# A decoder layer on one core: SyncE waits for each conv tile to land before it issues the next load

## The chip, the core and the metric

The kernel runs on one core of a Trainium2 chip. The metric is the device time of one launch in microseconds; times of single stretches come from one profiled execution, counted from the first instruction of its span.

## What is computed

One layer of a hybrid decoder, float32, for two groups that share the weights: 512 prompt tokens, and 8 sequences of 8 sample tokens (576 tokens in all, width 1024). Cut to what matters here:

```python
mod = silu(c) @ w_ada + b_ada                      # 6 x 1024 values per sequence
h = rmsnorm(x, norm_pre1) * (1 + sc1) + sh1
proj = h @ w_in                                    # bg, cg, ua, q, k, v, r, lr, ga, gb
...
conv_out = causal_dwconv(cg * ua, conv_buf, conv_w, conv_b)
y_a = bg * conv_out
o, gla_state_new = gla_recurrence(q, k, v, log_a, gla_state)
...
merged = sigmoid(ga) * y_a + sigmoid(gb) * y_b
x = x + g1 * rmsnorm(merged @ w_out, norm_post1)
h2 = rmsnorm(x, norm_pre2) * (1 + sc2) + sh2
a, gt = split(h2 @ w_up, 2)
f = (gelu(causal_dwconv(a, ffn_buf, ffn_conv_w, ffn_conv_b)) * gt) @ w_down
x = x + g2 * rmsnorm(f, norm_post2)
```

## The kernel before, in words

The weights are cut into 138 tiles of 128 x 1024 floats (512 KB). Each tile goes through the same four steps on four engines:

1. SyncE (SP) issues its load from HBM into a raw buffer (`load_raw`, line 575). Most tiles of `w_in` are 128 columns wide and are loaded as eight DMAs of 128 x 128 floats (64 KB each, line 586). All eight add to one semaphore, so a tile has landed when that semaphore has counted the eighth.
2. ScalarE (ACT) waits for the landing and rounds the tile to `w_hi` (`high`, line 806; the copy is line 827).
3. GpSimd (POOL) subtracts `w_hi` from the raw tile and writes the rest to `w_lo` (`low`, line 759, line 761).
4. TensorE (PE) multiplies with both parts (`channel_tile`, matmuls at line 1546): three products, 48 matmuls for a tile of 128 columns.

Each engine has its own program, written out by hand, and runs it strictly in order; the engines meet at semaphores only. What an engine waits for holds up all that stands behind it in its own program.

**The conv stage** has 32 tiles, here called conv tile 0 to 31 (`TILE_C1 + i` in the code). Eight groups of channels j take four tiles each: the two factors of the conv's input, its gate, and the merge gate (columns `cg`, `ua`, `bg`, `ga`). Four raw buffers serve them by turns: `raw[0]`, `raw[1]`, `raw_c[2]`, `raw_c[3]`. SP may load tile i once POOL has finished tile i - 4 (`raw_free`, line 304, a wait on `w_lo_done`), and ACT may round tile i once PE has finished the tile four before it, since `w_hi` and `w_lo` have four buffers each.

Between the conv tiles two other jobs are woven into the same stage:

- **The remaining columns of `w_ada`** come as 32 loads of 512 KB (`load_ada`, line 594, DMA at line 599) into four buffers. PE uses them in pairs (`ada_pair`, line 1669, matmuls at line 1678), one pair behind every second conv tile. SP may issue a pair of loads only when PE has used the pair two before it (semaphore `ada_mm`).
- **The scores of the gated linear attention**, level by level, one level for each j. ACT raises the decays to exponentials (`qd_exp`, line 361, and `kd_exp`, line 375), DVE multiplies them by q and k (`dve_level`, line 450; lines 462 and 466), and PE multiplies them in `score_item` (line 1621, matmuls at line 1651), ahead of the second tile of the next j. In ACT's program the exponentials of a level stand behind the rounding of that j's second tile.

SP's program for the stage, before the change:

```python
for n in (TILE_C1, TILE_C1 + 1):
    load_c1(n)
for i in range(4, 4 * KT):
    load_c1(TILE_C1 + i)
    if i >= 6 and i % 2 == 0:
        load_ada(i - 2)
        load_ada(i - 1)
load_ada(4 * KT - 2)
load_ada(4 * KT - 1)
```

Conv tiles 2 and 3 are loaded earlier, among the tiles of v. After the loop SP loads the first tiles of the next stage, and then, behind a wait for the last score, the sample states (`load_state`).

Of the kernel before, what the change touches and what calls it, by code (L numbers as in the profile page):

```python
# [66 lines left out]
TILE_C1 = TILE_V + 8  # L67
# [26 lines left out]
def layer_program(nc, a):  # L94
# [126 lines left out]
    def S(name):  # L221

        if name not in sems:
            sems[name] = nc.alloc_semaphore(name)
        return sems[name]
# [3 lines left out]
    def in_cols(c0):  # L229
        return w_in[:, c0:c0 + P].rearrange("(k p) c -> p k c", p=P)  # L230
# [69 lines left out]
    def raw_landed(n):  # L300

        return landed_at[n]
# [256 lines left out]
    def h2_shift(dve, x):  # L559
        _, dst, _, add = h2_views(MIXED[x])  # L560
        dve.wait_ge(S("h2_mul"), x + 1)
        dve.tensor_tensor(dst, dst, add, ALU.add).then_inc(S("h2_done"), 1)
# [8 lines left out]
    with nc.Block() as block:  # L571

        @block.sync
        def _(sp):
            def load_raw(n, src):

                if raw_free(n) > 0:
                    sp.wait_ge(S("w_lo_done"), raw_free(n))
                dst = raw_tile(n)[:, :]
                if len(src.shape) == 3:  # L580
                    dst = dst.rearrange("p (k c) -> p k c", k=src.shape[1])
                if in_blocks(n) == 1:
                    sp.dma_start(dst, src).then_inc(S(raw_name(n)), 16)
                else:
                    for i in range(KT):
                        sp.dma_start(dst[:, i, :], src[:, i, :]).then_inc(S(raw_name(n)), 16)  # L586
# [3 lines left out]
            def load_c1(n):  # L590
                i = n - TILE_C1
                load_raw(n, in_cols((IN_CG, IN_UA, IN_BG, IN_GA)[i % 4] + P * (i // 4)))

            def load_ada(x):

                if x >= 4:
                    sp.wait_ge(S("ada_mm"), (x - 4) // 2 + 1)
                c0 = 2 * D + 512 * (x // 4)
                sp.dma_start(k2(ada_raw[x % 4]), ada_v[x % 4, :, :, c0:c0 + 512]).then_inc(S(f"ada_raw_in{x % 4}"), 16)
# [7 lines left out]
            for name in ("b_ada", "norm_pre1", "norm_post1", "norm_pre2", "norm_post2"):  # L607
                n = a[name].shape[1] // P
# [10 lines left out]
            for i in range(3):  # L619
                n = min(P, 352 - P * i)  # L620
# [30 lines left out]

            for n in (TILE_C1, TILE_C1 + 1):
                load_c1(n)
            for i in range(4, 4 * KT):
                load_c1(TILE_C1 + i)
                if i >= 6 and i % 2 == 0:
                    load_ada(i - 2)
                    load_ada(i - 1)
# [56 lines left out]
            for i in range(3):  # L715
                n = min(P, 352 - P * i)
# [88 lines left out]
        def _(act):  # L805
# [222 lines left out]
            def ffn_up(i):  # L1028
                for e in range(2):
                    n = TILE_UP + 2 * e  # L1030
                    high(n + 3, i)
                    act.wait_ge(S("ring_free"), i * 4 + freed(n))
                    if e == 1 or not isinstance(i, int) or i > 0:
                        act.wait_ge(S("ftail_done"), i * 4 + 2 * e)
                    for src, dst, _, _ in conv_pieces(2 * e, ext, 2, TS + 2, 2):
                        act.activation(dst, src, ACT.Copy).then_inc(S("a_done"), 1)  # L1036
                    high(n + 4, i)
                    act.wait_ge(S("fconv"), i * 6 + (3 * e + 3))
                    act.activation(cv[:, :], cv[:, :], ACT.Gelu_apprx_tanh).then_inc(S("gelu_done"), 1)  # L1039
                    act.wait_ge(S("f_done"), i * 6 + (3 * e + 3))  # L1040
                    act.activation(row(f_hi, i * 2 + e), buf_b[:, 0:SEQ], ACT.Copy).then_inc(S("f_hi_done"), 1)
                    act.activation(row(f_smp, i * 2 + e)[:, 0:64], buf_b[:, SEQ:T], ACT.Copy).then_inc(S("f_hi_done"), 1)
# [924 lines left out]
```

## Time and profile before

| | us |
|---|---|
| median of 3 runs | 1036.38 |
| lowest and highest of them | 1033.21 and 1036.59 |
| the profiled execution, its own time | 1031.13 |
| its span, first to last instruction | 1029.4 |
| PE busy | 1004.1 |
| PE's weight loads busy (beside the matmuls) | 909.4 |
| DVE, ACT, POOL busy | 458.1, 368.2, 352.2 |

The conv stage runs on PE from about 152 us to 391 us. A busy PE means that matmuls follow on each other with no gap, not that the array is at its peak. Idle time of the other engines costs nothing as long as PE finds its operands in time. The DMA queue's own instructions (SPq) count as issue, not as busy time; the time from the issue of a DMA to its landing is shown apart.

### The profile page before, as it was taken

The page shows a single profiled execution, that of the slowest core. Times are in us where ns is not written, and L with a number is a line of the kernel's source. Part 1 is how long each engine was busy: PE and PEld are TensorE (multiplying, and loading weights), DVE is VectorE, ACT ScalarE, POOL GpSimd, SP SyncE. Part 2 cuts the span into 40 slices and gives each one's busy share as a digit, 9 for nine tenths or more (in the row PEclk, how much of TensorE's full clock was granted, in tenths as well). Part 3 has the DMA queues.
Part 4 walks back from the last instruction along what each step waited for, and adds up shares of the span by engine and source line. Part 5 has one row for each costly group of instructions (what it writes and reads, how often), then busy time and mean ns, then how long its engine had stood idle before and what let it go on. Part 6 is the DMA issues. An engine that isn't in the chain of part 4 may idle for free.

```text
span 1029.4 us, 19196 instructions
## 1 busy us (share of the span) xinstructions
PE 1004.1 (98%) x7823; PEld 909.4 (88%) x7823; DVE 458.1 (45%) x664; ACT 368.2 (36%) x556; POOL 352.2 (34%) x174
## 2 busy tenths in 40 slices
PE   7799999999999999999999989999999999999997
PEld 5499889999999999989988779999999999888886
DVE  2410204575666554534556767545544445300204
ACT  4433532233434342544443434333333333212212
POOL 2033433242433333233342034333344333333330
PEclk9999999999999999999999989999999999999999
DMA  9658333756664566545354023322222222222212
GB/s 347 173 81 200 106 87 85 142 96 143 176 161 119 134 159 96 135 105 120 103 160 143 1 79 93 95 82 82 82 82 82 82 82 89 74 82 82 84 69 92
DMA packets 143858, 115.33 MB, mean 112 GB/s; under 512 B 11098, under 2 KB 123506, under 8 KB 142770
## 3 DMA queue, kind: packets, MB, share of 16 engines
q1 hardware_dynamic: 143697, 114.38, 42.1%
q8 instruction: 48, 0.79, 0.3%
q14 instruction: 17, 0.13, 0.0%
q10 hardware_dynamic: 96, 0.04, 0.0%
HBM read 107.02 MB, written 7.35 MB: 111 GB/s over the span
## 4 chain that ended last, share of the span: by engine, by line
PE 92%; SPq 3%; DVE 3%; ACT 1%; issue 1%; DMA 0%; DVEq 0%; ACTq 0%
PE pair L1546 60%; PE pair L1598 16%; PE pair L1873 4%; SPq L586 2%; PE pair L1678 1%; PE pair L1651 1%; PE pair L1533 1%; PE pair L1773 1%; SPq L624 1%; PE pair L1590 1%; PE pair L1741 1%; PE pair L1730 1%; PE pair L1591 1%; PE pair L1592 1%; PE pair L1589 1%; SPq L626 1%
## 5 line engine op out<-in xcount | busy, mean ns | idle before, releaser
L761 POOL TENSOR_TENSOR w_lo<-raw,w_hi 128x1024 fp32r<-128x1024 f32 x108 | 263.5, 2441 | 493.9 <-ACT w_hi L827 493.8
L1546 PE MATMUL pair<-h_hi,w_hi 128*128 128x288 f32 x1568 | 346.3, 299 | 1.8 <-DVE h_lo L568 1.8
L1546 PE MATMUL pair<-h_hi,w_lo 128*128 128x288 f32 x1568 | 340.0, 295 | 0.0
L1546 PE MATMUL pair<-h_lo,w_hi 128*128 128x288 f32 x1568 | 339.7, 295 | 0.0
L1546 PEld LDWEIGHTS pair<-h_hi,w_hi 128*128 128x128 f32 x1568 | 253.7, 189 | 19.6 <-issue 16.0
L1546 PEld LDWEIGHTS pair<-h_hi,w_lo 128*128 128x128 f32 x1568 | 254.1, 189 | 0.0
L1546 PEld LDWEIGHTS pair<-h_lo,w_hi 128*128 128x128 f32 x1568 | 254.0, 189 | 0.0
L827 ACT ACTIVATE w_hi<-raw 128x1024 fp32r<-128x1024 f32 x110 | 116.1, 1058 | 173.9 <-PE pair L1592 98.8
L761 POOL TENSOR_TENSOR w_lo<-raw_c,w_hi 128x1024 fp32r<-128x1024 f32 x24 | 66.8, 2786 | 130.9 <-ACT w_hi L827 130.9
L441 DVE SCALAR_TENSOR_TENSOR cv<-ext,ffp,cv 128x592 f32<-128x592 f32 x44 | 83.0, 1886 | 5.7 <-DVE cv L438 3.0
L1598 PE MATMUL pair<-w_hi,f_hi 128*128 128x512 f32 x176 | 68.8, 391 | 0.0
L1598 PE MATMUL pair<-w_lo,f_hi 128*128 128x512 f32 x176 | 68.7, 390 | 0.0
L1598 PE MATMUL pair<-w_hi,f_lo 128*128 128x512 f32 x176 | 68.5, 389 | 0.0
L438 DVE TENSOR_SCALAR cv<-ext,ffp 128x592 f32<-128x592 f32 x22 | 15.1, 687 | 83.0 <-ACT ext L1036 83.0
L1039 ACT ACTIVATE cv<-cv 128x592 f32<-128x592 f32 x22 | 15.4, 700 | 89.5 <-DVE cv L441 89.5
L1036 ACT ACTIVATE ext<-pair 128x288 f32<-128x288 f32 (+2 forms) x66 | 17.1, 333 | 64.3 <-PE pair L1546 64.3
L1598 PEld LDWEIGHTS pair<-w_hi,f_lo 128*128 128x128 f32 x176 | 33.1, 188 | 7.0
L1598 PEld LDWEIGHTS pair<-w_hi,f_hi 128*128 128x128 f32 x176 | 33.0, 188 | 7.1
L1598 PEld LDWEIGHTS pair<-w_lo,f_hi 128*128 128x128 f32 x176 | 33.1, 188 | 6.8
L827 ACT ACTIVATE w_hi<-raw_c 128x1024 fp32r<-128x1024 f32 x24 | 25.2, 1055 | 29.1 <-PE pair L1546 12.9
L1414 DVE TENSOR_TENSOR y_half<-pair,smp_low 64x512 f32<-64x512 f32 x1 | 0.7, 683 | 63.5 <-ACT smp_low L1067 63.5
L1391 DVE TENSOR_TENSOR buf_b<-pair,cv 128x288 f32<-128x288 f32 (+2 forms) x66 | 19.5, 351 | 15.0 <-ACT cv L1039 15.0
(305 smaller groups left out, 1144.0 us busy)
## 6 DMA issues: line engine op xcount, KB each, us to landing
raw<-in_w_up SPq DMA_DIRECT2D x44, 512.0 KB, 3.8
raw<-in_w_in SPq DMA_DIRECT2D x256, 64.0 KB, 3.2
raw_c<-in_w_ada SPq DMA_DIRECT2D x32, 512.0 KB, 5.4
raw_c<-in_w_in SPq DMA_DIRECT2D x192, 64.0 KB, 4.1
raw<-in_w_down SPq DMA_DIRECT2D x22, 512.0 KB, 3.4
ada_first<-in_w_ada SPq DMA_DIRECT2D x8, 1024.0 KB, 13.9
raw<-in_w_in SPq DMA_DIRECT2D x8, 512.0 KB, 5.3
s_in<-in_state_gla SPq DMA_DIRECT2D x8, 512.0 KB, 5.9
```

The lines of the kernel that those rows point to most:

```text
L438: dve.tensor_scalar(dst[:, :], src[:, 2:EXT], w[2], b, ALU.mult, ALU.add).then_inc(S(name), 1)
L441: dve.scalar_tensor_tensor(dst[:, :], src[:, tap:tap + CONV], w[tap], dst[:, :], ALU.mult, ALU.add) \
L586: sp.dma_start(dst[:, i, :], src[:, i, :]).then_inc(S(raw_name(n)), 16)
L624: sp.dma_start(ada_first[:, i, :], w_ada[P * i:P * i + P, 0:2 * D]).then_inc(S(f"ada_in{i}"), 16)
L761: pool.tensor_tensor(lo, raw_tile(n)[:, :], hi.bitcast(F32), ALU.subtract).then_inc(S("w_lo_done"), 1)
L827: act.activation(dst, raw_tile(n)[:, :], ACT.Copy).then_inc(S("w_hi_done"), 1)
L1036: act.activation(dst, src, ACT.Copy).then_inc(S("a_done"), 1)
L1039: act.activation(cv[:, :], cv[:, :], ACT.Gelu_apprx_tanh).then_inc(S("gelu_done"), 1)
L1391: dve.tensor_tensor(piece(buf_b, lo, hi), src, cvp, ALU.mult).then_inc(S("f_done"), 1)
L1546: ins = pe.matmul(bank[pair][:, half, 0:HALF], w[:, i, :], x[:, i, HALF * half:HALF * half + HALF], start=i == 0 and p == 0, stop=i == KT ...
L1598: ins = pe.matmul(one_bank(banks[t])[0:m, :], x, w[:, i, :], start=first and i == 0 and p == 0, stop=last and i == 1 and p == 2)
L1873: ins = pe.matmul(bank[wo_pair(x)][0:n, c, :], xx, w[:, 512 * c:512 * c + 512], start=y == 0 and p == 0, stop=y == KT - 1 and p == len(pas ...
```

## The change

Inside the loop SP now waits, after it has issued the eight DMAs of a conv tile, until that tile's semaphore has counted them all. Only then does it go on, to the next tile or to the next pair of `w_ada` loads. That makes 28 waits, for conv tiles 4 to 31. `raw_landed` (line 300) gives the name and the count, the same as ACT waits for. No load, no buffer and no other engine's program is changed.

```diff
             for n in (TILE_C1, TILE_C1 + 1):
                 load_c1(n)
+            def wait_landed(n):
+
+                name, count = raw_landed(n)
+                sp.wait_ge(S(name), count)
+
             for i in range(4, 4 * KT):
                 load_c1(TILE_C1 + i)
+                wait_landed(TILE_C1 + i)
                 if i >= 6 and i % 2 == 0:
                     load_ada(i - 2)
                     load_ada(i - 1)
```

In SP's program the new waits stand on the first instruction behind each tile. Here is one round, a pair of `w_ada` loads, two conv tiles and the start of the next pair, before (raw_49 and raw_50 are `raw[0]` and `raw[1]`, raw_c_82 and raw_c_83 are `raw_c[2]` and `raw_c[3]`; raw_c_80, 81, 84 and 85 are the four buffers of `w_ada`):

```order
L599 DMA raw_c_80<-in_w_ada 128x2x512 [waits ada_mm]
L599 DMA raw_c_81<-in_w_ada 128x2x512 [waits ada_mm]
L586 DMA raw_c_83<-in_w_in 128x128 [waits w_lo_done]
L586 DMA raw_c_83<-in_w_in 128x128 x7
L586 DMA raw_49<-in_w_in 128x128 [waits w_lo_done]
L586 DMA raw_49<-in_w_in 128x128 x7
L599 DMA raw_c_84<-in_w_ada 128x2x512 [waits ada_mm]
```

The same place in SP's program, changed:

```order
L599 DMA raw_c_80<-in_w_ada 128x2x512 [waits ada_mm,raw_c_in2]
L599 DMA raw_c_81<-in_w_ada 128x2x512 [waits ada_mm]
L586 DMA raw_c_83<-in_w_in 128x128 [waits w_lo_done]
L586 DMA raw_c_83<-in_w_in 128x128 x7
L586 DMA raw_49<-in_w_in 128x128 [waits w_lo_done,raw_c_in3]
L586 DMA raw_49<-in_w_in 128x128 x7
L599 DMA raw_c_84<-in_w_ada 128x2x512 [waits ada_mm,raw_in0]
```

The order of the loads is the same. The tile that follows a pair of `w_ada` loads (raw_c_83) still starts right behind them; the second tile (raw_49) now waits for the first, and the next pair of `w_ada` loads for the second.

## Rows read from the trace of the kernel before

**Rows 1.** Busy time of each engine and granted clock, conv stage.
```profile
core 0: us, PE busy (x) PEld busy (x) DVE busy (x) ACT busy (x) POOL busy (x), PEclk, DMA share, GB/s
152.00:391.00 239.00, 238.98 (x2845) 221.21 (x2847) 144.21 (x168) 86.40 (x80) 82.54 (x31) 1.00 0.59 136
```

**Rows 2.** Waits of SP's queue, 160 to 365 us: total us, times, longest.
```profile
SPq L599 <- PE pair L1678: 62.7, 10, 13.8
```

**Rows 3.** Timeline of SP, conv stage: start us, us.
```profile
166.83 0.89 SPq L599 DMA_DIRECT2D raw_c<-in_w_ada  x2
...
302.50 1.40 SPq L599 DMA_DIRECT2D raw_c<-in_w_ada  x2
303.94 3.99 SPq L586 DMA_DIRECT2D raw<-in_w_in  x8
307.97 3.86 SPq L586 DMA_DIRECT2D raw_c<-in_w_in  x8
...
333.12 5.16 SPq L586 DMA_DIRECT2D raw<-in_w_in  x8
...
348.77 3.79 SPq L586 DMA_DIRECT2D raw_c<-in_w_in  x8
...
361.71 0.89 SPq L599 DMA_DIRECT2D raw_c<-in_w_ada  x2
```

**Rows 4.** Eighth DMAs of conv tiles 25, 29, 31: KB, us from issue to landing.
```profile
raw<-in_w_in SPq DMA_DIRECT2D x1, 64.0 KB, 2.7
...
raw<-in_w_in SPq DMA_DIRECT2D x1, 64.0 KB, 4.7
...
raw_c<-in_w_in SPq DMA_DIRECT2D x1, 64.0 KB, 4.5
```

**Rows 5.** Timeline of SP: issue of conv tile 6, with nothing ahead.
```profile
149.41 3.65 SPq L586 DMA_DIRECT2D raw_c<-in_w_in  x8
```

**Rows 6.** Eighth DMAs of conv tiles 0, 4, 6: issue to landing.
```profile
raw<-in_w_in SPq DMA_DIRECT2D x1, 64.0 KB, 2.0
...
raw<-in_w_in SPq DMA_DIRECT2D x1, 64.0 KB, 3.7
...
raw_c<-in_w_in SPq DMA_DIRECT2D x1, 64.0 KB, 3.4
```

**Rows 7.** DMAs issued in 206:256, then 290:360: KB, median us to landing.
```profile
raw_c<-in_w_in SPq DMA_DIRECT2D x16, 64.0 KB, 9.1
...
raw_c<-in_w_in SPq DMA_DIRECT2D x40, 64.0 KB, 3.9
```

**Rows 8.** Timeline of SP: a tile of q, then conv tiles 13 and 14.
```profile
67.58 3.65 SPq L586 DMA_DIRECT2D raw<-in_w_in  x8
...
213.22 6.04 SPq L586 DMA_DIRECT2D raw<-in_w_in  x8
219.31 8.98 SPq L586 DMA_DIRECT2D raw_c<-in_w_in  x8
```

**Rows 9.** Eighth DMAs of those three tiles: issue to landing.
```profile
raw<-in_w_in SPq DMA_DIRECT2D x1, 64.0 KB, 10.2
...
raw<-in_w_in SPq DMA_DIRECT2D x1, 64.0 KB, 9.9
...
raw_c<-in_w_in SPq DMA_DIRECT2D x1, 64.0 KB, 13.9
```

**Rows 10.** Timeline of ACT behind conv tile 25: start us, us.
```profile
316.40 1.06 ACT L827 ACTIVATE w_hi<-raw 128x1024 fp32r<-128x1024 f32 x1 [5.71 <-PE pair L1546]
317.47 1.28 ACT L373 ACT_TABLE_LOAD   x1
318.77 1.06 ACT L373 ACTIVATE qd<-pre 128x1024 f32<-128x1024 f32 x1
319.73 1.90 ACT L378 ACTIVATE kd<-suf 128x2048 f32<-128x2048 f32 x1
```

**Rows 11.** Timeline of DVE: the product with k at that level.
```profile
326.52 4.48 DVE L466 TENSOR_TENSOR kd<-kd,k 128x2048 f32<-128x2048 f32 x1
```

**Rows 12.** Timeline of PE: the scores of that level, ahead of conv tile 25.
```profile
338.66 0.70 PE L1651 MATMUL pair<-qd,kd 128*32 128x32 f32 x32
```

## The prediction

> **What bounds the kernel now.** I read the stage that the change touches first. In the conv stage PE is busy for 238.98 of 239.00 us at the full granted clock [rows 1]. So nothing that SP does there can make PE faster; it can only make PE wait. The question is how far the loads run ahead of PE, and how much of that lead the new waits use up.
>
> SP's own waits come next [rows 2]. Its largest wait in the stage is for PE's use of `w_ada` (line 1678): 62.7 us in 10 waits. SP has time to spare, and what holds it back is PE, which frees one pair of `w_ada` buffers behind every second conv tile. How long such a round lasts is read from SP's timeline [rows 3]: a pair of `w_ada` loads starts at 166.83 and another, 13 rounds later, at 361.71, so a round lasts 194.88 / 13 = 14.99 us. What SP does in one round stands there too: the `w_ada` pair takes about 1 us (0.89 to 1.40), a first tile 3.99 us, a second tile 3.86 us. That is about 9 us of issuing in a round of 15. The landings are overlapped with it and cost SP nothing.
>
> **The change part by part.** It removes and moves nothing; it adds 28 waits on SP. Behind each wait stand the next conv tile or the next pair of `w_ada` loads, and behind those, on ACT, POOL and PE, all that uses them. A wait costs what is left of the landing when the eighth DMA is issued. So a round of SP becomes: 1 us for `w_ada`, plus the first tile from its first issue to its landing, plus the same for the second.
>
> *The first tile*, behind a pair of `w_ada` loads: start to landing is the start of the eighth issue (7/8 of the issue time) plus its landing. Three cases [rows 3, 4]: 3.99 x 7/8 + 2.7 = 6.2 us, 5.16 x 7/8 + 4.7 = 9.2 us, 3.79 x 7/8 + 4.5 = 7.8 us. Mean 7.7 us.
>
> *The second tile* will have nothing ahead of it, since the first has landed. The nearest rows are those of tiles at the start of the stage, where the queue was empty [rows 5, 6]: 3.65 x 7/8 = 3.2 us to the eighth issue, and 2.0, 3.7 or 3.4 us for it to land. That makes 5.2 to 6.9 us, mean 6.2 us.
>
> *A calm round* is then 1.0 + 7.7 + 6.2 = 14.9 us, against PE's 14.99. That is a tie: SP's 6 us of spare time are gone, but it falls no further behind. By the shortest rows the round is 12.4 us and SP still waits for PE; by the longest it is 17.1 us and SP loses 2.1 us a round. I take the mean, as the rows lie on both sides of it, and keep both ends.
>
> *A slow round.* The landings are not always so quick. From 206 to 256 us the median of a 64 KB DMA was 9.1 us, from 290 to 360 us it was 3.9 us [rows 7]. In the slow stretch conv tile 13, behind a pair of `w_ada` loads, took 6.04 x 7/8 + 9.9 = 15.2 us, and conv tile 14 landed at 227.2 + 13.9 = 241.1, which is 12.4 us after tile 13 (218.8 + 9.9 = 228.7) [rows 8, 9]. One may think that the queue's own depth made this: several tiles were under way. But a tile of q, issued at 67.58 with the landing of the tile before it nearly done, took 3.65 x 7/8 + 10.2 = 13.4 us all the same [rows 8, 9]. So I expect slow stretches with one tile under way as well. A slow round is 1 + 15 + 13 = 29 us, 14 us over PE's. A stretch of 50 us holds 50 / 29 = 1.7 such rounds: SP falls 1.7 x 14 = 24 us behind.
>
> *How far SP may fall behind.* A late tile is late for three users, and I looked for the one with the least time. PE itself needs the tile after `w_hi` and `w_lo`. `w_ada` is used two rounds (30 us) after SP may load it. The tightest I find is ACT's order: the exponentials of the next score level stand behind the rounding of a group's second tile. If conv tile 25 lands at L, then 1.06 (rounding), 1.28 (table), 1.06 and 1.90 us (exponentials) [rows 10] and 4.48 us for DVE's product [rows 11] follow, 9.8 us in all, before PE can do the scores, which it did at 338.66 [rows 12]. So L may be 328.9. With SP just keeping up, L is 302.50 + 1.0 + 7.7 = 311.2. SP may be 17.7 us late.
>
> *The sum.* One slow stretch, as this trace shows it: 24 us behind, less 17.7 that nothing waits for, is 6.3 us of PE waiting. The calm rounds add nothing by the mean. The changed wait instructions themselves add no issue. Against the profiled execution's own time this is 1031.1 + 6.3 = 1037.4 us. The median of the runs, 1036.4, lies 5.3 us above that execution, so for a median I say **1043 us**. A change under 0.3% (3.1 us) can't be told from none here.
>
> *What comes after.* If SP leaves the stage late, the first tiles of the next stage and the sample states are late next. They stand behind the same loop without waits of the new kind, so SP issues them back to back and catches up; I cost this at nothing beyond the delay above. If that cover is gone, the same 17 us of lead is what would be missing there, and it would add a few us, inside the range.
>
> **A rule against the sum.** The slow rows [rows 7 to 9] are what makes the forecast; the rule to weigh is on what a landing costs under load. The Trainium skill (DMA: Bandwidth & Descriptors, Latency and other measured facts) says that HBM's access latency is the larger part of a DMA's fixed cost, and that a lighter load makes that cost smaller. By it the changed kernel, with one tile under way at a time, would see short landings only, and the sum would be nothing. The row of the q tile speaks against it; no row shows the conv stage itself at such a light load. It is the first rival below.
>
> **The rivals.**
>
> *Not slower: the lead absorbs it.* If landings stay short because never more than one tile and one `w_ada` pair are under way, no slow stretch arises. A round is then 12.4 to 14.9 us, SP is never late by 17.7 us, and the time stays at 1036.4. For it: PE has no gap in the stage and SP spends 62.7 us waiting for PE [rows 1, 2]. The same holds if there is a slow stretch but a shorter one: below 17.7 / 14 = 1.3 slow rounds, some 37 us, PE sees nothing. Half of the new waits, those ahead of `w_ada`, can also be met already when SP comes to its wait for PE. Chance 0.37.
>
> *Much slower: every round is longer than PE's.* By the longest calm rows, 17.1 us, SP loses 2.1 us in each of 13 rounds, 27 us, and with the slow stretch 24 + 22 (in the other 10.5 or so rounds) = 46 us; less 17.7 that is 10 to 28 us. Two slow stretches instead of one give 48 - 17.7 = 30 us. For it: SP has no other work to shorten. Against it: two of three calm rows are shorter. Time 1046 to 1066, most likely near 1056. Chance 0.14, counting what lies above 15 us.
>
> *Faster.* A quieter queue could quicken landings, but PE has no wait in the stage to lose [rows 1]. Time 1033 at best, by the scatter of the runs. Chance 0.04.
>
> **How the numbers follow.** The forecast, PE waiting for between 3 and 15 us, has 0.45; its own range is 1039 to 1051. To hold 8 in 10 the range must take in the absorbed case (0.37) and the lower part of the much slower one: 1034 to 1058. Slower by over 0.3% is 0.45 + 0.14 = 0.59, the same 0.37, faster 0.04.
>
> **What would show it.** SP's wait for PE (line 1678) should shrink from 62.7 us to under 20, with waits for landings of its own tiles in its place, some 3 us each in calm rounds and 10 in slow ones. ACT should wait more for landings in the conv stage. The first gap on PE should stand ahead of a score (line 1651) or a `w_ada` pair (line 1678) of the later groups, not ahead of the first tiles. The forecast is wrong if PE stays without a gap in the stage, or if rounds without a slow stretch already last longer than 16 us on SP.

## The result, and the profile after

The changed kernel takes **1052.05 us** (median of 6 runs, 1048.40 to 1055.56) against 1036.49 us for the kernel before (6 runs, 1030.77 to 1039.37): a ratio of 1.0154 [1.0124, 1.0184], 15.6 us slower. The forecast was 1043 us in a range from 1034 to 1058, slower with a chance of 0.59. The sign holds, and so does this wide range; the forecast's own range, 1039 to 1051, does not, and the loss is more than twice the 6.6 us that were forecast. The profiled execution of the changed kernel took 1051.49 us, with a span of 1049.8. Lines of the program behind the edit are 6 higher than before: PE's conv matmuls stand at L1552 (L1546), the scores at L1657 (L1651), the `w_ada` pairs at L1684 (L1678).

First the length of the stage, by PE's `w_ada` matmuls, which begin 14 us into it and end with it (least, median and greatest ns of one, then first and last us). Before:

```profile
L1678 PE MATMUL pair<-raw_c,c_wide x128: 589/593/617, 165.7 to 391.4; 128*32 128x512 f32 x128
```

After:

```profile
L1684 PE MATMUL pair<-raw_c,c_wide x128: 589/592/617, 166.8 to 408.6; 128*32 128x512 f32 x128
```

225.7 us became 241.8: **16.1 us** were lost here, which is as much as the whole difference of the medians. The waits of PE from 120 to 580 us (us in total, times, longest) say where:

```profile
PE pair L1657 <- DVE mod L505: 9.4, 1, 9.4
PE pair L1684 <- DMA raw_c<-in_w_ada: 1.8, 1, 1.8
PE pair L1657 <- DVE score L500: 1.7, 1, 1.7
```

PE had no gap in the stage before [rows 1]; now it has three, at 265.71, 274.77 and 284.21 us, 12.9 us in all. (A fourth wait, of 1.3 us far behind the stage, is the same in both kernels.) SP's waits from 160 to 405 us, where it had waited 62.7 us for PE [rows 2] and 6.2 us for POOL:

```profile
SPq L586 <- DMA raw<-in_w_in: 29.6, 6, 9.2
SPq L586 <- DMA raw_c<-in_w_in: 28.4, 6, 8.7
SPq L599 <- DMA raw_c<-in_w_in: 26.2, 7, 8.5
SPq L599 <- DMA raw<-in_w_in: 20.1, 6, 7.8
SPq L597 <- PE pair L1684: 15.0, 2, 12.6
SPq L599 <- PE pair L1684: 0.5, 1, 0.5
```

SP now waits 104 us for landings, in 25 waits, and only 15.5 us for PE. What that does to its rounds is in SP's timeline (start us, us; compare [rows 3, 8]):

```profile
168.01 0.89 SPq L599 DMA_DIRECT2D raw_c<-in_w_ada  x2
...
176.72 3.65 SPq L586 DMA_DIRECT2D raw<-in_w_in  x8
184.18 1.83 SPq L599 DMA_DIRECT2D raw_c<-in_w_ada  x2
...
201.54 2.29 SPq L599 DMA_DIRECT2D raw_c<-in_w_ada  x2
...
225.17 3.79 SPq L586 DMA_DIRECT2D raw<-in_w_in  x8
238.24 3.65 SPq L586 DMA_DIRECT2D raw_c<-in_w_in  x8
...
271.26 0.89 SPq L599 DMA_DIRECT2D raw_c<-in_w_ada  x2
...
363.44 0.89 SPq L599 DMA_DIRECT2D raw_c<-in_w_ada  x2
```

From one pair of `w_ada` loads to the next, a round took 16.2 us and 17.4 us ahead of the slow tiles. The three rounds that hold conv tiles 12 to 15 took 69.7 us (201.54 to 271.26), the next six 92.2 us, 15.4 each. PE's pace is 14.99 [rows 3], so SP never catches up. Tile 13, issued at 225.17, held SP for 13.1 us.

The chain of waits ahead of the long gap, followed back from the scores at 293.61 (start us, us):

```profile
275.56 5.80 DMA raw<-in_w_in
...
282.46 1.28 ACT L373
283.75 1.06 ACT qd L373
...
286.65 2.29 DVE kd L466
288.94 1.15 DVE suf L479
290.11 1.53 DVE pre L481
...
293.28 0.19 DVE mod L505
...
293.61 1.05 PE pair L1657 x64
294.66 8.93 PE pair L1552 x48
```

It begins with the landing of conv tile 17, the second tile of its group, and runs through ACT's rounding and exponentials to DVE, as the prediction drew it. Behind the product (L466), however, come three more steps: two sums (L479, L481) and the sum into `mod` (L505, in `take_mod`), for which the scores wait as well. The last row shows a price that was not in the forecast: tile 17's 48 matmuls took 8.93 us, where those of tile 21, which also follow on scores, took 6.57 (its row in the chain):

```profile
326.69 6.57 PE pair L1552 x48
```

Three stretches of the stage (columns as in [rows 1]) show why:

```profile
152.00:287.00 135.00, 128.73 (x1558) 118.33 (x1556) 61.11 (x84) 41.13 (x39) 38.39 (x15) 1.00 0.49 98
287.00:300.00 13.00, 6.39 (x87) 6.39 (x88) 8.46 (x8) 4.59 (x5) 3.46 (x2) 0.50 0.45 137
300.00:408.00 108.00, 107.83 (x1186) 99.91 (x1188) 62.07 (x77) 41.44 (x37) 37.59 (x15) 1.00 0.57 146
```

Between 287 and 300 us the granted clock was 0.50, the 1.2 GHz level, after PE had stood still; behind it the clock was 1.00 again.

### The profile page after: what moved, and what is told of

It is laid out like the page before. It is cut to its first block, busy times and chain, and to the rows that moved or that the text cites. A ratio compares the mean times of both kernels' runs of the same rounds, so it can differ in the third digit from the quotient of the medians.

```text
span 1049.8 us, 19224 instructions
## 1 busy us (share of the span) xinstructions
PE 1010.8 (96%) x7823; PEld 915.5 (87%) x7823; DVE 449.3 (43%) x664; ACT 368.6 (35%) x556; POOL 349.3 (33%) x174
## 4 chain that ended last, share of the span: by engine, by line
PE 80%; DMA 8%; SPq 5%; DVE 3%; ACT 2%; issue 1%; DVEq 0%; ACTq 0%
PE pair L1552 50%; PE pair L1604 16%; PE pair L1879 4%; DMA raw<-in_w_in 4%; SPq L586 3%; DMA raw_c<-in_w_in 3%; DMA ada_first<-in_w_ada 2%; PE pair L1539 1%; PE pair L1684 1%; PE pair L1779 1%; SPq L599 1%; PE pair L1657 1%; PE pair L1596 1%; PE pair L1747 1%; PE pair L1736 1%
## 5 line engine op out<-in xcount | busy, mean ns | idle before, releaser
L1552 PE MATMUL pair<-h_hi,w_hi 128*128 128x288 f32 x1568 | 348.2, 300 | 1.8 <-DVE h_lo L568 1.8
L1552 PE MATMUL pair<-h_hi,w_lo 128*128 128x288 f32 x1568 | 341.6, 296 | 0.0
L1552 PE MATMUL pair<-h_lo,w_hi 128*128 128x288 f32 x1568 | 341.4, 296 | 0.0
L1552 PEld LDWEIGHTS pair<-h_hi,w_hi 128*128 128x128 f32 x1568 | 254.7, 189 | 19.6 <-issue 16.4
L1552 PEld LDWEIGHTS pair<-h_lo,w_hi 128*128 128x128 f32 x1568 | 255.0, 189 | 0.0
L1552 PEld LDWEIGHTS pair<-h_hi,w_lo 128*128 128x128 f32 x1568 | 254.8, 189 | 0.0
L833 ACT ACTIVATE w_hi<-raw 128x1024 fp32r<-128x1024 f32 x110 | 116.2, 1058 | 215.9 <-DMA raw<-in_w_in 105.9
L767 POOL TENSOR_TENSOR w_lo<-raw_c,w_hi 128x1024 fp32r<-128x1024 f32 x24 | 64.2, 2676 | 134.6 <-ACT w_hi L833 134.6
L438 DVE TENSOR_SCALAR cv<-ext,ffp 128x592 f32<-128x592 f32 x22 | 14.9, 678 | 87.7 <-ACT ext L1042 87.7
L1045 ACT ACTIVATE cv<-cv 128x592 f32<-128x592 f32 x22 | 15.4, 699 | 89.3 <-DVE cv L441 89.3
L1042 ACT ACTIVATE ext<-pair 128x288 f32<-128x288 f32 (+2 forms) x66 | 17.1, 332 | 69.1 <-PE pair L1552 69.1
L1206 DVE TENSOR_TENSOR ext<-pair,buf_a 128x288 f32<-128x288 f32 (+2 forms) x24 | 7.1, 351 | 49.1 <-PE pair L1552 39.4
```

The costliest lines, as they stand in the source:

```text
L438: dve.tensor_scalar(dst[:, :], src[:, 2:EXT], w[2], b, ALU.mult, ALU.add).then_inc(S(name), 1)
L767: pool.tensor_tensor(lo, raw_tile(n)[:, :], hi.bitcast(F32), ALU.subtract).then_inc(S("w_lo_done"), 1)
L833: act.activation(dst, raw_tile(n)[:, :], ACT.Copy).then_inc(S("w_hi_done"), 1)
L1552: ins = pe.matmul(bank[pair][:, half, 0:HALF], w[:, i, :], x[:, i, HALF * half:HALF * half + HALF], start=i == 0 and p == 0, stop=i == KT ...
```

## The experiments

The question was what makes conv tiles 12 to 15 slow, since they carry most of the loss, and what the rest of the loss hangs on. Theory A: their *addresses* do; the channels of group 3 lie in columns 384 to 511 of each block of 1024 columns of `w_in`. Theory B: the moment of the launch does, whatever the addresses. Theory C: no tile counts for more than another, and all 28 waits cost alike. Stage lengths below are from the first to the last `w_ada` matmul, as above.

**Other columns for group 3**, in the changed kernel (e1) and in the one before (e8):

```diff
-load_raw(n, in_cols((IN_CG, IN_UA, IN_BG, IN_GA)[i % 4] + P * (i // 4)))
+load_raw(n, in_cols((IN_CG, IN_UA, IN_BG, IN_GA)[i % 4] + P * (4 if i // 4 == 3 else i // 4)))
```

> The changed kernel, but the four tiles of conv group 3 are read from the columns of group 4 (so group 3's outputs hold group 4's numbers; shapes, bytes and waits are the same). Theory A, the slow landings belong to the addresses of group 3's columns: the first-to-last landing of tiles 12 to 15 falls from 8 to 10 us to 4 to 6 us, SP is at most some 12 us late, less than the 16 us that nothing waits for, PE has no gap in the conv stage, and the time is that of the kernel before, ratio 0.997 to 1.003. Theory B, they belong to the moment (what the other engines do between 205 and 265 us): nothing changes, ratio 1.012 to 1.018. Theory C, all 28 waits add up alike: the ratio stays above 1.008.

> The kernel before, with group 3's tiles read from group 4's columns (as the first run, but without the waits). Both theories: PE has no gap in the stage either way, ratio 0.997 to 1.003. Theory A also says that SP no longer stands issuing without a break from 213 to 280 us, and waits for PE by 15 us or more longer in the stage; theory B that its waits stay at about 63 us.

e1: 1037.05 us, ratio 0.999 [0.9974, 1.0006]. With all 28 waits in place, the loss is gone when four tiles of 32 come from other columns. The stage lasts 227.3 us, 1.6 us longer than in the kernel before. DMAs of its tiles 12 to 15 (us from issue to landing, median):

```profile
raw<-in_w_in SPq DMA_DIRECT2D x16, 64.0 KB, 3.3
raw_c<-in_w_in SPq DMA_DIRECT2D x16, 64.0 KB, 3.7
```

The same four tiles in the changed kernel:

```profile
raw<-in_w_in SPq DMA_DIRECT2D x16, 64.0 KB, 6.1
raw_c<-in_w_in SPq DMA_DIRECT2D x16, 64.0 KB, 6.6
```

But SP's timeline of e1 also shows that rounds without one slow tile are longer than PE's:

```profile
168.44 0.89 SPq L599 DMA_DIRECT2D raw_c<-in_w_ada  x2
...
365.83 0.89 SPq L599 DMA_DIRECT2D raw_c<-in_w_ada  x2
```

Twelve rounds in 197.4 us are 16.45 us each, 1.46 over PE's. That adds up to 17.5 us by the end, about the whole lead. PE's one wait in the stage shows that the edge was just touched:

```profile
PE pair L1657 <- DVE mod L505: 1.3, 1, 1.3
```

e8, the kernel before with the same columns: 1038.59 us, ratio 1.0009 [0.9993, 1.0025]. Quick columns are worth nothing where loads overlap; SP only waits longer for PE, from 160 to 365 us (62.7 in [rows 2]):

```profile
SPq L599 <- PE pair L1678: 83.4, 14, 13.7
```

**The slow columns loaded later** (e2): groups 3 and 5 exchange their columns.

```diff
-load_raw(n, in_cols((IN_CG, IN_UA, IN_BG, IN_GA)[i % 4] + P * (i // 4)))
+load_raw(n, in_cols((IN_CG, IN_UA, IN_BG, IN_GA)[i % 4] + P * {3: 5, 5: 3}.get(i // 4, i // 4)))
```

> The changed kernel with the columns of conv groups 3 and 5 exchanged in the loads (their outputs are exchanged with them). Theory A: the slow landings move to conv tiles 20 to 23, the gap on PE moves from the scores of level 4 (near 284 us) to those of level 6 (near 340 us), ratio 1.010 to 1.018. Theory B: slow landings and gap stay where they are, tiles 12 to 15 and level 4, with the same ratio.

1052.83 us, ratio 1.015 [1.0121, 1.0178]; stage 241.3 us. Same loss, another place: from 202 to 268 us SP's rounds are now 16.0 to 17.6 us, and the long ones come 65 us later (SP's timeline; tile 20 at 277.40, where tile 12 was at 212.20, tile 21 at 290.04, tile 22 at 303.12):

```profile
277.40 3.65 SPq L586 DMA_DIRECT2D raw<-in_w_in  x8
289.10 0.89 SPq L599 DMA_DIRECT2D raw_c<-in_w_ada  x2
290.04 3.80 SPq L586 DMA_DIRECT2D raw<-in_w_in  x8
303.12 4.45 SPq L586 DMA_DIRECT2D raw_c<-in_w_in  x8
```

PE's gaps moved with them, to 310.85, 330.33, 339.89 and 347.92 us, 11.5 us in all. e1 and e2 settle it for theory A: what is slow is a set of columns, not a stretch of the launch. The trace of the kernel before already pointed there: the next stage's two tiles from columns 384 to 511 (of r and gb), issued from 394.85 us on, had a median of 9.1 us there too, the two tiles ahead of them 4.5.

**Which columns** (e9): groups 0 to 7 loaded from 32 columns further each.

```diff
-load_raw(n, in_cols((IN_CG, IN_UA, IN_BG, IN_GA)[i % 4] + P * (i // 4)))
+load_raw(n, in_cols((IN_CG, IN_UA, IN_BG, IN_GA)[i % 4] + (384 + (-128, -96, -64, -32, 0, 32, 64, 96)[i // 4])))
```

> The changed kernel with the loads of conv groups 0 to 7 taken at columns 256, 288, 320, 352, 384, 416, 448 and 480 of each block of w_in instead of 0, 128, 256 to 896 (all groups' outputs hold other columns; shapes, bytes and waits are the same). One look at how the landing of a tile depends on its address. If only columns 384 to 511 are slow: first-to-last landing near 5 us for group 0, rising from group 1 on, near 9 us for group 4 (384), falling again to group 7. If a whole range of columns or rows is slow, most groups are slow. If it is the moment, group 3 alone is slow.

One run of 1120.46 us beside 1036.66 for the kernel before. Here are groups 2 to 6, by the row of the third and fourth tile of each (from columns 320, 352, 384, 416, 448; us from issue to landing, median):

```profile
raw_c<-in_w_in SPq DMA_DIRECT2D x16, 64.0 KB, 7.3
...
raw_c<-in_w_in SPq DMA_DIRECT2D x16, 64.0 KB, 7.5
...
raw_c<-in_w_in SPq DMA_DIRECT2D x16, 64.0 KB, 5.9
...
raw_c<-in_w_in SPq DMA_DIRECT2D x16, 64.0 KB, 4.2
...
raw_c<-in_w_in SPq DMA_DIRECT2D x16, 64.0 KB, 4.0
```

There is no sharp border: among the starts shown the peak is at column 352, and at 448 the landings are nearly as quick as in e1. Most groups were slow at once, and the stage grew with them. Why these columns are slow, no run here shows. The Trainium skill (DMA: Bandwidth & Descriptors, Latency and other measured facts) tells of copies that fall to half their rate when the rows of a DMA lie certain large powers of two apart, and calls the cause an inference; in w_in the rows of all these tiles lie equally far apart, so no run here shows that rule, and only the starting column differs.

**Fewer waits** (e3: only the four of group 3; e4: all but those four; e6: only second tiles; e7: only first tiles). In place of `wait_landed(TILE_C1 + i)`, one line in each kernel:

```diff
+if i // 4 == 3: wait_landed(TILE_C1 + i)      # e3
+if i // 4 != 3: wait_landed(TILE_C1 + i)      # e4
+if i % 2 == 0: wait_landed(TILE_C1 + i)       # e6
+if i % 2 == 1: wait_landed(TILE_C1 + i)       # e7
```

> Only the 4 waits of conv group 3 (tiles 12 to 15) are kept of the 28. Theory A (four slow tiles one after the other are the loss): SP comes to group 3 with no lateness instead of about 3 us and is not held by tiles 16 and 17, so the gap is some 5 to 8 us smaller than with all waits: 5 to 11 us, ratio 1.005 to 1.011. Theory C (28 waits add up alike): 4/28 of 15.6 us, 2 us, ratio 1.000 to 1.004.

> The 24 waits outside conv group 3 are kept, its 4 are left out. Theory A: SP is late by about 3 us before group 3 and by some 10 us behind it (as in the kernel before), less than the 16 us of lead: no gap on PE, ratio 0.997 to 1.004. Theory C: 24/28 of 15.6 us, ratio 1.010 to 1.016.

> Only the 14 waits on the second tile of a round are kept (those ahead of the loads of w_ada); the two tiles of a round go out back to back. Theory A: a slow round is then 1 + about 2 + 2 x 10 = 23 us instead of 26 to 29, 8 us over PE's, so that SP is some 16 us late after two of them, at the edge of its lead: 0 to 5 us, ratio 1.000 to 1.006. Theory C: half of 15.6 us, ratio 1.006 to 1.010.

> Only the 14 waits on the first tile of a round are kept (those between the two conv tiles); the loads of w_ada go out behind the second tile's issue. Theory A: the second tile's landing runs beside the next pair of w_ada loads and the next tile's issue, a slow round is about 22 to 24 us, ratio 1.000 to 1.006. Theory C: half of 15.6 us, ratio 1.006 to 1.010.

| kernel | waits | median us | ratio to before | stage | PE's gaps |
|---|---|---|---|---|---|
| e3 | 4 | 1044.00 | 1.0074 [1.0049, 1.0100] | 231.6 | 3.5 |
| e4 | 24 | 1045.36 | 1.0088 [1.0061, 1.0115] | 234.0 | 5.2 |
| e6 | 14 | 1042.55 | 1.0052 [1.0034, 1.0071] | 232.6 | 4.2 |
| e7 | 14 | 1039.48 | 1.0032 [1.0011, 1.0054] | 229.4 | 2.1 |

Four waits on the slow tiles, with nothing added elsewhere, cost 7.2 us. e4 is the miss: leaving the slow tiles without a wait was to save most of the loss, and did not. SP's timeline shows why (the rows of line 586 are tiles 15 and 16; the wait behind tile 16 is the first one since group 2):

```profile
237.78 2.22 SPq L599 DMA_DIRECT2D raw_c<-in_w_ada  x2
240.05 9.89 SPq L586 DMA_DIRECT2D raw_c<-in_w_in  x8
249.99 7.26 SPq L586 DMA_DIRECT2D raw<-in_w_in  x8
262.14 1.39 SPq L599 DMA_DIRECT2D raw_c<-in_w_ada  x2
```

Tile 16 lands behind all that was issued ahead of it, so SP, which goes on at 262.14, met the group's delay there after all: this round lasted 24.4 us. A wait that is left out moves the slow landing to the next wait. In none of the four does the loss follow the number of waits: what counts is how far SP slips beyond the lead, and rounds with fewer waits win time back (in e3 the round from 285.81 to 296.75 took 10.9 us).

**Shorten the chain to the scores**, twice. e5 puts ACT's exponentials ahead of the second tile's rounding; e10 lets DVE take `mod` ahead of the level's two sums:

```diff
 # e5, ACT
-high(n + 5)
 if j + 1 < KT:
     qd_exp(act, j + 1)
...
 if 0 < j < KT - 1:
     kd_exp(act, j + 1)
+high(n + 5)
 # e10, DVE, in dve_level, ahead of the sum into suf
+if lv > 1: take_mod(dve, lv - 2)
 # and in the stage's loop
-if j > 0:
+if j == KT - 1:
     take_mod(dve, j - 1)
```

> The changed kernel, with ACT's exponentials of the next score level ahead of the rounding of a group's second tile instead of behind it. If ACT's order is what turns the late tile 17 into a late score: the 9.4 us gap ahead of the scores of level 4 goes, and what is left is tile 17 itself, landing near 281 us plus 3.5 us for rounding and rest, against 281 us when PE wants it: 3 to 5 us, with the two small gaps before it 5 to 8 us in all, ratio 1.004 to 1.009. If the landing alone sets the gap, whatever stands on ACT: ratio 1.012 or more.

> The changed kernel with one DVE instruction moved: the sum that sets mod for the previous group (line 505, which the next scores wait for) goes ahead of the two sums into suf and pre of the level instead of behind them. If the chain from the landing of tile 17 to the scores is what the trace of the changed kernel shows (rounding, exponentials, product, two sums, mod: 12.2 us), it gets 1.2 + 3.3 = 4.5 us shorter, the 9.4 us gap becomes some 5 us, the half-speed stretch behind it may shorten, and the time is 1.009 to 1.012 of the kernel before. If the landing of the tile itself (rounding and the rest for PE) or the loads of w_ada are what sets the gap, nothing is gained: 1.013 to 1.017. In both cases the lateness of SP stays as it is, near 29 us at its worst.

Both did at the gap what they should: 9.39 us fell to 2.88 in e5 and to 4.62 in e10. Both then missed in time: e5 took 1053.27 us, ratio 1.0146 [1.0121, 1.0171], e10 1056.28, ratio 1.0176 [1.0158, 1.0194]. PE's waits in e5, from 160 to 440 us:

```profile
PE pair L1657 <- DVE score L500: 6.0, 3, 2.9
PE pair L1670 <- DVE rows_ada L1244: 4.8, 1, 4.8
```

And in e10:

```profile
PE pair L1658 <- DVE mod L506: 5.9, 3, 4.6
PE pair L1671 <- DVE rows_ada L1245: 4.6, 1, 4.6
```

A new gap stands in both at 408 us, right behind the stage, ahead of the matmuls that use `rows_ada`. In e5 the chain to it begins with the landing of the next stage's first tile, at 400.00. The stage got shorter, 236.9 and 237.6 us against 241.8, but the new gap took 4.8 and 4.6 us: PE's gaps make 12.3 us in e5 and 13.0 in e10, against 12.9. SP was late by as much as before, and what PE did not pay at the scores it paid at the stage's end, with a stretch at the 1.2 GHz level behind that gap too (granted clock 0.50 from 413 to 419 us in e10). The forecast's "lead" is therefore not one of this one chain: another user with about as little stands behind it.

No kernel here is faster than the one before; its PE has no gap in the stage to win.

## Why the prediction was right in sign and wrong in size

- **PE bounds the stage, and only a wait of PE can change the time: right.** So is what the waits do to SP: its wait for PE fell from 62.7 us [rows 2] to 15.5 (under 20 was forecast), with 104 us of waits for landings in its place. ACT's waits for landings grew as forecast, from 28.1 to 122.5 us between 150 and 400 us.
- **The slow landings: the size was right, partly by luck, and the nature wrong.** The term said 1.7 slow rounds of 14 us, 24 us. Measured: 69.7 us for the three rounds of tiles 12 to 15, less 3 x 14.99, is 24.8 us. Two errors came near to cancelling: the round with two slow tiles, 13 and 14, took 26.2 us and not 29, and there were four slow tiles, two rounds' worth and not 1.7. And the slowness was read as a stretch of time that comes with tiles of any columns, and e1 and e2 show a set of columns. The row that was to prove it, the tile of q with an empty queue [rows 8, 9], was itself such a tile: head 3 of q lies in columns 384 to 511 of its block.
- **The rule on lighter load: the sum went by the row of the q tile, and these columns did stay slow.** The Trainium skill (DMA: Bandwidth & Descriptors, Latency and other measured facts) says that a lighter load makes a DMA's fixed cost smaller. The trace agrees in part: the DMAs of tiles 14 and 15 fell from 9.1 us [rows 7] to 6.6 when only one tile, and at most a pair of `w_ada` loads ahead of it, was under way, while those of tiles 12 and 13 stayed near 6 (5.9 and 6.1). But the lighter load did not make them short: at the same load other columns took 3.3 and 3.7 us in e1.
- **A calm round as long as PE's: the step that failed most.** 14.9 us was forecast, a tie that adds nothing. It was 16.2 and 17.4 us ahead of the slow tiles, 15.4 behind them, 16.45 in e1. That is the prediction's own sign of being wrong: rounds without a slow stretch that last longer than 16 us. The second tile held SP for 7.5 us in the first round (176.72 to 184.18), where 6.2 had been taken from tiles at the start of the stage [rows 5, 6]. The ends that were kept, 12.4 and 17.1 us, held nearly all of these. What makes calm landings longer here than in the rows that were taken, no run tried apart. Up to tile 17 two calm rounds cost 3.6 us and the start of its own round 1.4 (281.36 - 271.26 = 10.1 against 8.7): 5.0 us, and the slow term adds 0.8 to the 24. **5.7 us** of the miss.
- **The lead: slightly too long.** 17.7 us was forecast with a chain of 9.8 us from landing to scores. The chain was 12.25 us (281.36 to 293.61), since the scores also wait for `mod` behind DVE's two sums, though the product itself took only 2.29 us of the 4.48 that were forecast. With this level's times the lead is: scores wanted at 284.21 - 1.68 - 1.81 = 280.72; less 12.25 is 268.5; less the landing had SP kept up, 168.01 + 5 x 14.99 + 1.0 + 7.7 = 251.7, is 16.8 us. **0.9 us** of the miss.
- **The clock behind a gap: not in the sum at all.** The stage lost 16.1 us and PE's gaps make 12.9; the rest, **about 3 us**, is work at the granted clock of 0.50, of which tile 17's matmuls alone took 8.93 - 6.57 = 2.36 us. The forecast had no term for it.
- **The sum again.** Late at tile 17: 281.36 - 251.7 = 29.7 us; less 16.8 is 12.9. That this is the sum of the gaps follows from how the 16.8 was worked out; it is no second proof. With 3 us of clock, 15.9 us, against 16.1 measured. From the forecast's 6.3 us the way is + 5.7 + 0.9 + 3.0 = 15.9.
- **The place of the gaps.** Ahead of a score and a `w_ada` pair, as forecast; but "of the later groups" missed: with the slow tiles in group 3 the first came at 265.71 us, ahead of tile 15 of group 3 itself, and the longest ahead of tile 17, in the group behind it.
- **What comes after, "at nothing".** In the changed kernel nothing was added right behind the stage: from its last `w_ada` matmul to the first product with `h_lo` it was 207.4 us in both. That held because PE had been held back already: e5 and e10 show the same lead missing at the stage's end, as the prediction had feared ("the same 17 us of lead is what would be missing there").
- **The rivals.** "The lead absorbs it" falls with the landings that stayed slow; e1 shows where it would have been right: without the slow columns the loss is nothing, though only just. "Much slower, every round longer than PE's" names a cause that did work, at 0.4 to 2.4 us a round where it had said 2.1 in each. The result lies inside this rival's times (1046 to 1066), just above the 15 us of waiting where the forecast's own range ended. "Faster" has nothing for it.
- **The median.** 5.3 us had been added since the profiled execution of before lay that far below the median. That was right: 1036.4 + 16.1 is 1052.5.

## What to carry to other kernels

A queue that looks half idle can still be hiding long landings: before loads are made to wait for each other, add up their landings for one round, and compare that with the consumer's round, not the issue times with it. A pace just over the consumer's costs nothing until the lead is used up, and after that costs all of it, plus, behind the longest gap here, work at the lower clock. And when some loads of one shape are slower than others, compare their addresses before their times: swapping the columns of two groups tells the two apart in one run.

## What the runs showed of the hardware

Loads of one shape, on one queue, differ by their columns alone: medians of 6.1 and 6.6 us against 3.3 and 3.7 from issue to landing, with a peak of 7.4 and 7.5 at column 352 (e9). Overlapped, this cost nothing (e8 against before); with one tile at a time it decided whether there was a loss at all (e1). The cause stays open.

The FFN stage ran at two paces in different executions, at the same granted clock. From 700 to 800 us, before (columns as in [rows 1]):

```profile
700.00:800.00 100.00, 100.00 (x772) 100.00 (x771) 50.92 (x89) 33.35 (x65) 38.24 (x16) 1.00 0.29 84
```

After:

```profile
700.00:800.00 100.00, 100.00 (x752) 100.00 (x751) 49.98 (x85) 32.16 (x63) 37.00 (x16) 1.00 0.29 84
```

772 matmuls against 752 in 100 us of a busy PE is 2.6%. It belongs to the execution, not to the waits: the trace of e4, with 24 of them, has 772, and that of e8, without any, has the slower pace. From the first product with `h_lo` to the last, the stage took 280.5 us before and in e4, 286.8 in e8, and 283.8 in the changed kernel, whose granted clock alone stayed at 1.00 at the stage's start (from 614 to 640 us, against 0.66 from 598 to 603 us before). So the stage makes 3.3 of the 20.4 us between the two profiled spans, where the medians differ by 15.6. What sets the pace was not tried.
